# Weight sums of the seven-product down projections: VectorE additions replaced by copies and adding transfers

## The edit

`weight_sum` and its calls on VectorE go. Panels of the seven-product blocks are loaded as four transfers, one for each quarter, into `raw_q`, which lies over `raw_panels`. For each sum SyncE issues a transfer that copies one quarter into `w_sum`, and GpSimd issues a transfer that adds the other term in place (`accum_op=ALU.add`). `form_hi` and `form_lo` wait for and read these instead. Some semaphores of earlier stages are used again for the counts.

```diff
+    raw_q = place("raw_quarters", [128, 2, 4, 4, 128], at=16512)
...
+            def load_quarters(layer, b, j, p0):
+                n, p = 4 * fast_ix(layer, b) + j, p0 + 8 * b + 4 + j
+                if j < 2:
+                    sp.wait_ge(lo_done, 2 * p - 2)
+                    sp.sem_inc(raw_in[j], 32)
+                else:
+                    sp.wait_ge(lo_done, PAIR_T[n - 2] + 2)
+                for quarter in range(4):
+                    odd, m = quarter // 2, quarter % 2
+                    sp.dma_start(w_quarter(j % 2, quarter),
+                                 ff2_v[layer][:, KC * b + odd:KC * b + KC:2, 256 * j + 128 * m:256 * j + 128 * m + 128]
+                                 ).then_inc(quarter_in(n, quarter)[0], 16)
+
+            def copy_terms(layer, b, j):
+                n = 4 * fast_ix(layer, b) + j
+                def copy(k, quarter):
+                    sp.wait_ge(*quarter_in(n, quarter))
+                    sp.dma_start(w_sum[:, k, :, :], w_quarter(j % 2, quarter)).then_inc(sum_cp[k], 16)
+                if j:
+                    sp.wait_ge(lo_form, LO_FORM0 + 5 * (n - 1) + 2)
+                    sp.wait_ge(*summed(n - 1, S_ABD))
+                copy(S_BD, Q_D)
+                if j:
+                    sp.wait_ge(lo_form, LO_FORM0 + 5 * (n - 1) + 5)
+                copy(S_AB, Q_A)
+                if j:
+                    sp.wait_ge(*summed(n - 1, S_ABCD))
+                copy(S_ABD, Q_A)
+                if j:
+                    sp.wait_ge(lo_done, form_count(n - 1, 5))
+                copy(S_ABCD, Q_C)
...
-                    for j in range(4):
-                        n, p = 4 * fast_ix(layer, b) + j, p0 + 8 * b + 4 + j
-                        if j < 2:
-                            sp.wait_ge(lo_done, 2 * p - 2)
-                        else:
-                            sp.wait_ge(lo_done, form_count(n - 2, 6))
-                            sp.wait_ge(ws_add, WS_ADD0 + 4 * (n - 2) + 4)
-                        sp.dma_start(raw[:, j % 2, :, :], ff2_v[layer][:, KC * b:KC * b + KC, 256 * j:256 * j + 256]).then_inc(raw_in[j % 2], 16)
+                    load_quarters(layer, b, 0, p0)
+                    load_quarters(layer, b, 1, p0)
+                    copy_terms(layer, b, 0)
+                    copy_terms(layer, b, 1)
+                    for j in (2, 3):
+                        load_quarters(layer, b, j, p0)
+                        copy_terms(layer, b, j)
...
+            def add_term(n, k, term):
+                pool.wait_ge(*copied(n, k))
+                pool.dma_start(w_sum[:, k, :, :], term, accum_op=ALU.add).then_inc(sum_acc[k], 16)
+            def add_bd(n):
+                pool.wait_ge(*quarter_in(n, Q_B))
+                add_term(n, S_BD, w_quarter(n % 2, Q_B))
+            def add_ab(n):
+                pool.wait_ge(*quarter_in(n, Q_B))
+                add_term(n, S_AB, w_quarter(n % 2, Q_B))
+            def add_abd(n):
+                pool.wait_ge(*summed(n, S_BD))
+                add_term(n, S_ABD, w_sum[:, S_BD, :, :])
+            def add_abcd(n):
+                pool.wait_ge(*summed(n, S_ABD))
+                add_term(n, S_ABCD, w_sum[:, S_ABD, :, :])
+            def sum_pairs(n0, n1):
+                for n in range(n0, n1):
+                    add_bd(n)
+                    add_ab(n)
+                    add_abd(n)
+                    add_abcd(n)
...
-            for c in range(34, 48):
-                load_second(c)
+            for B in range(2):
+                for c in range(34 + 8 * B, 38 + 8 * B):
+                    load_second(c)
+                add_bd(4 * B)
+                load_second(38 + 8 * B)
+                add_ab(4 * B)
+                add_abd(4 * B)
+                load_second(39 + 8 * B)
+                add_abcd(4 * B)
+                if B == 0:
+                    load_second(40)
+                    load_second(41)
+                sum_pairs(4 * B + 1, 4 * B + 4)
...
             pool.wait_ge(norm[3]["h"], KC)
+            sum_pairs(8, 16)
...
-                    act.wait_ge(ws_add, WS_ADD0 + 4 * n + W_SUM[k] + 1)
+                    act.wait_ge(*summed(n, W_SUM[k]))
...
-                V.tensor_tensor(w_sum[:, k, :, :], terms[0], terms[1], ALU.add).then_inc(ws_add, 1)
```

More of the change, by code:

```diff
@@ L236, in trunk_kernel @@
         pg_in = [sem(f"pg_in{i}") for i in range(8)]
+        q_in, Q_IN0 = pg_in, 128
+        sum_cp, SUM_CP0 = (c_in, vec_in, x_in, const_in), (48, 48, 80, 192)
+        sum_acc, SUM_ACC0 = ada0_in[4:8], 32
         vq_in = [sem("vq_in0"), sem("vq_in1"), sem("vq_in2")]
@@ L245, in trunk_kernel @@
             "scores_then_products", "att_maxima", "normalised_then_combined", "exps_then_weight_sums", "turns_then_bank_copies", "turned_act_then_form_hi", "turned_dve_then_form_lo", "values_then_gates", "att_out_then_hid_sums", "mix_hi_then_hid_hi", "mix_rdy_then_hid_lo"))
-        prod, ws_add, hi_form, lo_form, t_add = a_s, a_exp, a_ev, a_ev2, a_out
+        prod, hi_form, lo_form, t_add = a_s, a_ev, a_ev2, a_out
         hid_hi, hid_lo, bank_cp, comb, gate_rdy = mix_hi, mix_rdy, a_tp, a_nrm, a_o
-        PROD0, WS_ADD0, HI_FORM0, LO_FORM0, T_ADD0 = NH, 4 * NH, 2 * NH, 2 * NH, NH // 2
+        PROD0, HI_FORM0, LO_FORM0, T_ADD0 = NH, 2 * NH, 2 * NH, NH // 2
         HID_HI0, HID_LO0, BANK_CP0, COMB0, GATE_RDY0 = KC, KC, 4 * NH, 5 * NH, NH // 2
@@ L341, in trunk_kernel, with w_quarter, quarter_in, copied @@
         PAIR_T = [T + 16 * b + 8 + 2 * j for T in (T_FF0, T_FF1) for b in FAST for j in range(4)]
-        def w_quarter(buf, p, odd, m):
-            return buf[:, p % 2, odd:KC:2, 128 * m:128 * m + 128]
+        Q_A, Q_B, Q_C, Q_D = range(4)
+        def w_quarter(slot, quarter):
+            return raw_q[:, slot, quarter, :, :]
+        def quarter_in(n, quarter):
+            return q_in[4 * (n % 2) + quarter], Q_IN0 + 16 * (n // 2 + 1)
+        def copied(n, k):
+            return sum_cp[k], SUM_CP0[k] + 16 * (n + 1)
+        def summed(n, k):
+            return sum_acc[k], SUM_ACC0 + 16 * (n + 1)
+        S_BD, S_ABD, S_AB, S_ABCD = range(4)
         def w_part(buf, k):
@@ L357, in form_count @@
             return PAIR_T[n] + FORM_ORDER[n % 4].index(k) - 4
-        W_RAW = {0: (0, 0), 3: (1, 0), 6: (1, 1)}
-        W_SUM = {1: 0, 2: 1, 4: 2, 5: 3}
+        W_RAW = {0: Q_A, 3: Q_C, 6: Q_D}
+        W_SUM = {1: S_BD, 2: S_ABD, 4: S_AB, 5: S_ABCD}
         MIX = [0, 4, 5, 1, 6, 2, 7, 3]
@@ L718, in form_hi @@
                 n, t = 4 * B + j, PAIR_T[4 * B + j]
-                p = t // 2
                 if j == 0:
@@ L726, in form_hi @@
                 if k in W_RAW:
-                    act.wait_ge(raw_in[p % 2], 16 * (p // 2 + 1))
-                    src = w_quarter(raw, p, *W_RAW[k])
+                    act.wait_ge(*quarter_in(n, W_RAW[k]))
+                    src = w_quarter(n % 2, W_RAW[k])
                 else:
-                    act.wait_ge(ws_add, WS_ADD0 + 4 * n + W_SUM[k] + 1)
+                    act.wait_ge(*summed(n, W_SUM[k]))
                     src = w_sum[:, W_SUM[k], :, :]
@@ L1628, in form_lo @@
             def form_lo(B, j, k):
-                n, t = 4 * B + j, PAIR_T[4 * B + j]
-                p = t // 2
+                n = 4 * B + j
                 if k < 5:
@@ L1635, in form_lo @@
                     dve.wait_ge(hi_done, form_count(n, k))
-                src = w_quarter(raw, p, *W_RAW[k]) if k in W_RAW else w_sum[:, W_SUM[k], :, :]
+                src = w_quarter(n % 2, W_RAW[k]) if k in W_RAW else w_sum[:, W_SUM[k], :, :]
                 V.tensor_tensor(w_part(w_lo, k), src, w_part(w_hi, k).bitcast(f32),
                                 ALU.subtract).then_inc(lo_form if k < 5 else lo_done, 1)
[L1640 to L1660, removed]
-                V.tensor_tensor(w_sum[:, k, :, :], terms[0], terms[1], ALU.add).then_inc(ws_add, 1)
             def hid_rest(dst, src, n, negative=False):
@@ L1690, in fast_up @@
                         form_lo(B, 0, FORM_ORDER[0][2 * (s - 5) + 1])
-                    if s == 7:
-                        for k in range(3):
-                            weight_sum(B, 1, k)
                     dve.wait_ge(relu_r, 32 * layer + 8 * b + s + 1)
@@ L1713, in fast_up @@
                         hid_t4_lo(Q, i)
-                    for k in {4: (0, 1), 5: (2,), 6: (3,)}.get(s, ()):
-                        weight_sum(B, 0, k)
             def fast_down(layer, b):
@@ L1784, in fast_down @@
                 sum_c12(0)
-                weight_sum(B, 1, 3)
                 add_c12(0)
@@ L1791, in fast_down @@
                 for j in range(1, 3):
-                    for k in range(3):
-                        weight_sum(B, j + 1, k)
                     form_lo(B, j + 1, 0)
-                    weight_sum(B, j + 1, 3)
                     form_lo(B, j + 1, 1)
```

## The program it belongs to

```python
def trunk(x, c, paged, ...):
    for layer in range(DEPTH):                      # DEPTH = 2
        ...                                         # attention + conv (layer 0) or gated MLP (layer 1)
        x = x + g1[:, None, :] * mix
        h = modulate(rms_norm(x, norm_g[layer, 1]), sh2, sc2)
        x = x + g2[:, None, :] * (jnp.square(jax.nn.relu(h @ w_ff1[layer])) @ w_ff2[layer])
    return rms_norm(x, g_final), ...
```

## The kernel as it stood

| what | before |
|---|---|
| time, median of 2 runs | 1336.87 us (1336.57 to 1337.16) |
| profiled execution, span | 1336.9 us |
| TensorE matmul busy | 1308.7 us (98%) |
| VectorE busy | 785.6 us (59%) |
| ScalarE busy | 534.8 us (40%) |
| GpSimd busy | 193.3 us (14%) |
| mean granted TensorE clock | 0.996 |
| DMA, HBM read | 189.82 MB |

### Its profile

The page is one execution under the profiler, slowest core; times in us unless marked ns, Lnnn a source line. Parts: engine busy times, 40 slices in busy tenths (PEclk is TensorE's granted clock), DMA queues, the critical chain, the costliest instruction groups (busy, mean ns, idle before and its releaser), DMA issues.

```text
span 1336.9 us, 26135 instructions
## 1 busy us (share of the span) xinstructions
PE 1308.7 (98%) x10430; PEld 1220.3 (91%) x10430; DVE 785.6 (59%) x1511; ACT 534.8 (40%) x968; POOL 193.3 (14%) x270
## 2 busy tenths in 40 slices
PE   8999999999999999999999999999999999999997
PEld 6789877788898998998999999999999999999997
DVE  3534432676554646956954653667556488697465
ACT  3433431555333524534533331324344354454354
POOL 4200063881310200000000210002101000000000
PEclk9999999999999999999999999999999999999999
DMA  9977788214664446354252332213223313314232
GB/s 334 380 235 256 244 267 276 96 64 168 212 221 158 158 158 197 119 189 158 95 172 66 95 95 64 68 64 95 95 64 111 95 63 100 120 65 127 88 133 99
DMA packets 128833, 195.97 MB, mean 147 GB/s; under 512 B 5884, under 2 KB 104713, under 8 KB 125652
## 3 DMA queue, kind: packets, MB, share of 16 engines
q1 hardware_dynamic: 112004, 122.83, 28.4%
q0 software_dynamic: 16720, 71.64, 15.2%
HBM read 189.82 MB, written 4.62 MB: 145 GB/s over the span
## 4 chain that ended last, share of the span: by engine, by line
PE 89%; DVE 4%; DMA 2%; issue 2%; ACT 1%; POOL 1%; SPq 0%; POOLq 0%; DVEq 0%; ACTq 0%
PE gemm L2012 62%; PE gemm L2470 11%; PE gemm L2441 3%; PE aux_ps L2047 2%; PE gemm L2168 2%; DMA raw_panels<-in_w_in_ab 1%; PE stat_ps L2180 1%; PE aux_ps L2216 1%; PE stat_ps L2358 1%; ACT P L1021 1%; PE stat_ps L2116 1%; DVE w_lo L1637 1%; DMA ada_w<-in_w_ada 1%; PE aux_ps L2097 1%; DMA v_third<-in_cache_v 1%
## 5 line engine op out<-in xcount | busy, mean ns | idle before, releaser
L2012 PE MATMUL gemm<-h_split,w_hi 128*128 128x272 f32 (+1 forms) x3328 | 569.7, 293 | 3.8 <-DVE w_lo L1194 1.8
L2012 PEld LDWEIGHTS gemm<-h_split,w_hi 128*128 128x128 f32 x3328 | 470.7, 189 | 42.9 <-issue 37.0
L2012 PE MATMUL gemm<-h_split,w_lo 128*128 128x272 f32 (+1 forms) x1664 | 346.4, 289 | 0.0
L2012 PEld LDWEIGHTS gemm<-h_split,w_lo 128*128 128x128 f32 x1664 | 263.0, 188 | 0.0
L1194 DVE TENSOR_TENSOR w_lo<-raw_panels,w_hi 128x1024 fp32r<-128x1024 f32 x160 | 195.0, 1222 | 110.2 <-ACT w_hi L692 109.0
L692 ACT ACTIVATE w_hi<-raw_panels 128x1024 fp32r<-128x1024 f32 x160 | 167.6, 1052 | 177.4 <-PE gemm L2012 145.7
L2012 PE MATMUL gemm<-hid_split,w_hi 128*128 128x272 f32 x1024 | 170.6, 288 | 0.0
L2012 PEld LDWEIGHTS gemm<-hid_split,w_hi 128*128 128x128 f32 x1024 | 144.7, 188 | 0.0
L2012 PE MATMUL gemm<-hid_split,w_lo 128*128 128x272 f32 x512 | 105.8, 288 | 0.0
L2470 PE MATMUL gemm<-hid_t,w_hi 128*128 128x272 f32 x512 | 97.9, 288 | 0.5 <-DVE c_sum L1736 0.4
L2470 PEld LDWEIGHTS gemm<-hid_t,w_hi 128*128 128x128 f32 x512 | 80.1, 188 | 1.2 <-issue 1.2
(11 more groups left out here) (356 smaller groups left out, 1837.7 us busy)
## 6 DMA issues: line engine op xcount, KB each, us to landing
raw_panels<-in_w_ff SPq DMA_DIRECT2D x68, 1024.0 KB, 5.4
ada_w<-in_w_ada POOLq DMA_DIRECT2D x36, 1024.0 KB, 5.4
kv_ring<-in_cache_k SPq DMA_DIRECT2D x64, 256.0 KB, 3.5
raw_panels<-in_w_in_ab SPq DMA_DIRECT2D x12, 1024.0 KB, 12.2
kv_ring<-in_cache_v POOLq DMA_DIRECT2D x36, 256.0 KB, 4.4
raw_panels<-in_w_in_c SPq DMA_DIRECT2D x8, 1024.0 KB, 5.5
v_third<-in_cache_v POOLq DMA_DIRECT2D x28, 256.0 KB, 5.3
ada_first<-in_w_ada POOLq DMA_DIRECT2D x8, 512.0 KB, 12.3
```

The lines of the kernel that those rows point to most:

```text
L2012: ins = mm(G[slot][:, 512 - T0W * (1 - half):512 + (T0W + rows) * half], w[:, s, k, :], rhs(k, part, T0W * half, T0W + rows * half), start ...
```

## On the chip

Run time went up by 7.3%.

The changed kernel takes 1433.89 us (median of 2, 1430.15 to 1437.63) against 1336.87 us before: 7.3% slower, ratio 1.0733 with a 95% interval of 1.0706 to 1.0760. The profiled execution took 1437.63 us, its span is 1436.0 us.

The account below looks back on a forecast made before the run. TensorE was taken to bound the kernel; late sums would cost some 4.5 us, then some 1.5 us each for the third and fourth panels, 7.5 us per stretch, 30 us for four, giving 1367 us, range 1343 to 1400.

Parts of the forecast that it names:

- That VectorE's time brings nothing back: Taking the additions off VectorE gives back some 0.2 us per seven-product stretch, under 1 us in all four.
- That the sums come late and stop TensorE through the partial sum's copy and the bank copy behind them on ScalarE: On ScalarE, B+D's conversion delays the partial sum's copy some 4.5 us; A+B+C+D delays bank copies, some 1.5 us each.
- That load, copy and add would take 14.4 us to B+D: From the first panel's freed buffer (near 544): load 6.5, copy 3.5, add 4.4 us, so B+D is ready at 558.4.
- That the chain from one panel to the next, copy, add, add, takes 12.3 us, 2 us over the pace, and a stretch loses 7.5 us, 30 us in all: Between panels, 3.5 + 2 x 4.4 = 12.3 us against one panel per 10.2 us; 7.5 us lost per stretch, 30 us for four.
- That TensorE's speed stays as it was: In the stretches TensorE was counted at the full clock as before, about 1.5 us per product, with no loss.
- The other side: On-chip transfers take 2 and 3 us, B+D is ready at 554.4, nothing is lost: 1338 us; within 2%: 0.42.

## Review

### Why the prediction was right in direction and wrong in size

Four stretches of the kernel multiply with seven products. In each, four weight panels follow one another, and a panel begins with ScalarE's copy of a PSUM bank (the bank copy). Each panel needs four sums of its quarters, B+D, A+B+D, A+B and A+B+C+D, which ScalarE and VectorE then convert into high and low parts.

The main cause of the 7.3% is that the conversion of a weight sum, on ScalarE and VectorE, now waits for a copy and adding transfers one behind the other (for the third panel a load ahead of them), and that these two engines, which work in order, hold bank work for TensorE behind it. With the adding transfers left out and the copies kept the kernel took 1345.58 us against 1342.97 us. With the same adding transfers running in layer 1 but nobody waiting for them, the two stretches there took 35.5 and 34.4 us; they took 31.0 us each before and 49.7 and 49.4 us in the changed kernel. So neither the copies nor the traffic by themselves make the loss: of the 18.7 us in the first of these, 2.2 us are the copies and 2.4 us the traffic, and some 14 us are the waiting.

*That VectorE's time brings nothing back.* Right. VectorE was freed of 37 us, and with the adding transfers left out (VectorE busy 749.7 us) the kernel was still not faster; TensorE had been busy 40.78 of 41.00 us in the first stretch.

*That the sums come late and stop TensorE through the partial sum's copy and the bank copy behind them on ScalarE.* Right in kind, but the largest wait was not in it. Of TensorE's 46.3 us of waits for bank work in the stretches, 6.4 us are for the partial sum's copy and 11.2 us for the bank copy; 28.7 us are for `c_sum`, an add that frees a bank and stands on VectorE behind the low part of A+B+D. When the bank work was moved ahead of the conversions, the kernel still took 1422.49 us: the wait moved to the bank copy behind A+B+C+D. So the order decides which instruction is waited for, and only some 4 us per stretch of how long.

*That load, copy and add would take 14.4 us to B+D.* Too short, but not by much: in the first stretch it was 16.8 us (555.1 to 571.92). The prediction put the load at 6.5 us, a little over the 5.4 us of before, and copy and add at 3.5 and 4.4 us, as page loads of that size ran in the kernel before; in the stretch the load took 8.3 us from its first issue, the copy 2.3 us and the add 5.1 us. The DMA engines were 0.91 busy, since load, copies and adds of neighbouring panels now run at once; the prediction allowed for that in the load alone.

*That the chain from one panel to the next, copy, add, add, takes 12.3 us, 2 us over the pace, and a stretch loses 7.5 us, 30 us in all.* This is the step that failed. The four stretches lost 72 us, 18 us each. From the conversion of A+B+D of the third panel to that of the fourth pass 16.7 us in the first stretch and 15.8, 17.2 and 16.1 us in the others, 5.6 to 7.0 us over the pace of 10.2 us; the add that ends it took 8.0, 6.8, 9.2 and 6.1 us where the sum had 4.4 us. The 8.0 us add ran beside loads for the next block, with the DMA engines 0.86 busy; the add behind it, with 0.44, took 3.4 us. That the traffic makes the difference is not shown.

The steps from one panel's bank copy to the next are longer by 4.4, 8.8 and 6.1 us in the first stretch, where the prediction had nothing, 4.5 us and 1.5 us. The first was put at nothing without a reason: the second panel's A+B+C+D is copied only when that of the first panel has been converted (555.1), reached ScalarE at 565.14 and held the bank copy behind it. In the second step the prediction followed B+D to the partial sum's copy, but not A+B+D to `c_sum`, where TensorE waited 3.86 us. That the third panel's load starts late is harmless by itself: with the quarters and their late loads, and the sums on VectorE, the kernel took 1336.84 us.

*That TensorE's speed stays as it was.* The sum took this for granted. Behind a wait of 3.86 us a pair of matmuls took 0.79 us instead of 0.41 us, the granted clock of the first stretch was 0.81 instead of 1.00, and the matmuls of the whole kernel were busy 33.3 us longer. The Trainium skill, "TensorE: Matmul & The Clock Gate", Part 1, says that the default state is throttled and activity releases the throttle; the trace agrees in the place shown, where the slow pair follows the wait. In TensorE's time this is a third of the loss, but no run shows that a full clock would give it back: in the first stretch the chain that ended last has no TensorE piece from 552.8 to 596.7 us, so there the sums set the pace and faster matmuls would have waited longer.

*What was not in the sum.* GpSimd, which issues the adds, also issues the loads of `w_ada`, in order. It stood 19.2 us waiting for the first panel's copy and then issued a load that was needed at once:

```profile
523.85 0.91 POOL L718 DMA_DIRECT2D w_sum<-raw_quarters  x1 [19.17 <-DMA w_sum<-raw_quarters]
524.42 0.89 POOL L552 DMA_DIRECT2D ada_w<-in_w_ada  x1
```

```profile
532.17 1.94 PE L2108 MATMUL aux_ps<-ada_w,cT 128*32 128x512 f32 x8 [7.83 <-DMA ada_w<-in_w_ada]
```

TensorE waited 7.83 us there and 8.22 us in the next block; the two pieces of the span, ahead of the two stretches of layer 0, grew by 21.6 us, the clock behind the waits among it. With these loads put ahead of the adds the waits went and the kernel took 1422.20 us; the first stretch then took 55.8 us instead of 50.9 us.

*The other side.* The prediction's way to no change was that on-chip transfers beat page loads, 2 us for a copy and 3 us for an add. The copy of B+D did land in 2.3 us; the adds of the first stretch took 3.3 to 8.0 us, with a median of 5.0 us.

What stays open: how much of the waiting is the adding itself. With plain transfers in the adds' place the kernel took 1403.23 us, so about 31 of the 97 us go with it; but in the first stretch of layer 1 the third panel's A+B+D came as late (20.4 against 20.7 us from the load's issue), and most of the gain there lay in the last step to a bank copy, which fell from 17.7 to 13.9 us. The other stretches divide it otherwise, and no run here splits it further.

### What to carry to other kernels

An engine that is busy 59% but never waited for has nothing to give back; before work is moved off it, add up the new path from the moment its buffer comes free to the moment its result is needed, for every panel and every instruction that waits, with the new traffic in it, and compare that with the pace. In engines that work in order, a late operand stops first what stands behind its consumer; look at what that is, and who waits for it. An engine that takes over issues with waits holds back its other issues too: check what else it feeds.

### What the runs showed of the hardware

An adding transfer of 256 KB inside the on-chip memory costs the DMA engines about twice a plain one. From the shares of the GpSimd queue (its share times the span, less that of the kernel with quarters and VectorE sums, 15.0% of 1340.9 us, over 64 transfers, counted as if nothing else of the queue changed): (301.6 - 201.1) / 64 = 1.57 us of all 16 engines for an adding transfer, (246.7 - 201.1) / 64 = 0.71 us for a plain one, with 144 packets against 80. GpSimd itself takes longer to issue it; adding and then plain (ns min/median/max):

```profile
L718 POOL DMA_DIRECT2D w_sum<-w_sum x32: 841/854/1202, 527.5 to 1307.5; - x32
```

```profile
L718 POOL DMA_DIRECT2D w_sum<-w_sum x32: 536/537/544, 523.7 to 1275.7; - x32
```

The Trainium skill, "DMA: Bandwidth & Descriptors", section on the anatomy of one DMA, puts a transfer issued by GpSimd at about 2.0 us plus bytes over 436 GB/s, an estimate of 2.6 us for 256 KB. The plain transfers on the GpSimd queue agree with it (2.7 us median for those out of the quarters); the adding ones took 3.3 to 9.2 us in the stretches, with medians of 4.3 to 5.0 us.

DMA engines that are 0.91 busy cost TensorE little when the transfers that fill them are not waited for: with the adds running beside, the first stretch of layer 1 took 35.5 us instead of 33.2 us, at the full clock.
